# Gate decays computed inside the gated linear attention's input projection instead of in a stage behind it

## The diff under test

`decay_stage` is gone. Its parts stand in the projection stage:

- The weights of the two low-rank projections lie side by side (48 columns, a copy of the second 16 standing at column 32), so that one sequence of 24 products, in place of 48, makes both in one bank, at partitions 0 and 32.
- The gate product has 17 rows: the bias is a row of the weights against a row of ones. Four of them (direction 0) follow the slices 2 to 5 of chunk 0, four (direction 1) those of chunk 1, each into a bank of its own.
- VectorE takes m = min(z, 0) and u = 2m - z out of the bank (that is -|z|); ScalarE takes the exponential and the logarithm of u between its own splits; VectorE subtracts u from m in the next chunk.
- The modulation pieces per slice beside chunks 1 to 5 change from 1, 2, 2, 2, 1 to 1, 1, 2, 2, 2, and the places of the products that reduce them move accordingly. The row that holds a reduced sum is single in place of double.
- The five tables are loaded in the projection stage.
- The decays of the two directions lie in two places in memory, and `gla_stage` reads them there.

The rest of the diff only follows these moves in `gla_stage` and the list of stages.

```diff
@@ -1692,8 +1692,16 @@
 
 
 QR, KR, VR, GT = LO, LO + XT * HALF, LO + XT * HALF + NT * HALF, LO + XT * HALF + NT * HALF + NT * D
-LR, WG = GT + XT * D, GT + XT * D + 2 * HALF
-GDEC = HI + 4 * D
+LR, WG = GT + XT * D, GT + XT * D + HALF
+GU = WG + HALF
+DECAY_AT = (XR + XT * D, BIAS)
+GTAB = HI + 8 * D
+assert GU + NT * HALF <= KEEP and GTAB + 10 * P <= BIAS
+
+
+def gla_tables(f):
+    c0 = GTAB
+    return f(c0, 2, 2, P), f(c0 + 4 * P, 2, P), f(c0 + 6 * P, 2, P), f(c0 + 8 * P, P), f(c0 + 9 * P, 2, CHUNK)
 
 
 def gla_project_stage(T):
@@ -1704,23 +1712,32 @@
     hT = T.r(HI, 2, KD, NT * P)
     w = T.r(MOD, 2, KD, HALF)
     q, k_, v, gate = f(QR, XT, HALF), f(KR, NT, HALF), f(VR, NT, D), f(GT, XT, D)
-    lrT, w_lr, w_lr2 = f(LR, 2, HALF), f(MOD + 8 * D, KD, 2 * RANK), T.r(MOD + 8 * D + KD * 2 * RANK, 2, KD, 2 * RANK)
+    lrT, w_g, u = f(LR, HALF), f(WG, HALF), f(GU, NT, HALF)
+    decay = [f(at, NT, HALF) for at in DECAY_AT]
+    w_lr, w_lr2 = f(MOD + 8 * D, KD, 3 * RANK), T.r(MOD + 8 * D + KD * 3 * RANK, 2, KD, 3 * RANK)
+    tm, end_x, end_c, all16, low_half = gla_tables(f)
     dests = [(q, 0, XT), (k_, 0, NT), (v, 0, NT), (v, HALF, NT), (gate, 0, XT), (gate, HALF, XT)]
-    acc, bias, row = f(GATE2, 2, HALF), f(GATE2 + 2 * HALF, 2, HALF), f(HI + 8 * D, 2, HALF)
-    assert HI + 9 * D <= BIAS
+    acc, bias, row = f(GATE2, 2, HALF), f(GATE2 + 2 * HALF, 2, HALF), f(MOD + 8 * D + 3 * KD * 3 * RANK, HALF)
     ones, silu = f(KEEP + K_ONE, P), f(KEEP + K_SILU, 2, KD)
     rows_of_w = T.slot(2).rearrange("p (h k) n -> p h k n", h=2)
 
     pieces = [(m, k) for m in range(len(GLA_SUMS)) for k in range(KD)]
-    beside = {1: 1, 2: 2, 3: 2, 4: 2, 5: 1}
-    total_at = {(1, 1): 0, (1, 5): 1, (2, 1): 2, (2, 5): 3, (3, 1): 4, (3, 5): 5, (4, 1): 6, (5, 1): 7}
-    kept_by = {2: 2, 3: 4}
+    beside = {1: 1, 2: 1, 3: 2, 4: 2, 5: 2}
+    total_at = {(1, 1): 0, (2, 1): 1, (2, 5): 2, (3, 1): 3, (3, 5): 4, (4, 1): 5, (4, 5): 6, (5, 1): 7}
+    kept_by = {2: 1, 3: 3}
+
+    gate_at = {(0, 2): (0, 0), (0, 3): (0, 1), (0, 4): (0, 2), (0, 5): (0, 3), (1, 2): (1, 0), (1, 3): (1, 1), (1, 4): (1, 2), (1, 5): (1, 3)}
+
+    def gate_bank(d, n):
+        return (2, 3, 6, 7)[n] if d == 0 else n
+
     with ExitStack() as ctx:
         (lr_landed, lr_high, lr_low, proj_done, proj_evac, lr_done, w_high, w_low, w_used, zeroed,
-         sum_step, half_used, acc_ready, sum_psum, sum_kept, row_stored0, row_stored1) = T.sems(
+         sum_step, half_used, acc_ready, sum_psum, sum_kept, row_stored0, row_stored1, gate_landed, tab_landed, z_psum, z_ready, u_out, ln_out, ln_taken) = T.sems(
             ctx, "lr_landed", "lr_high", "lr_low", "gproj_done", "gproj_evac", "lr_done", "gw_high", "gw_low", "gw_used",
             "g_zeroed", "g_sum_step", "g_half_used",
-            "g_acc_ready", "g_sum_psum", "g_sum_kept", "g_row_stored0", "g_row_stored1")
+            "g_acc_ready", "g_sum_psum", "g_sum_kept", "g_row_stored0", "g_row_stored1", "gate_landed", "g_tab_landed", "z_psum", "z_ready",
+            "u_out", "ln_out", "ln_taken")
         half_landed, bias_landed, row_stored = T.half_landed, T.bias_landed, (row_stored0, row_stored1)
         with nc.Block() as block:
             @block.gpsimd
@@ -1740,26 +1757,51 @@
 
             @block.sync
             def _(sp):
-                sp.dma_start(w_lr, t["gla_w_in"][0][:, 6 * HALF:].rearrange("(k p) n -> p k n", p=P)).then_inc(lr_landed, 16)
-
+                for to, cols in ((slice(0, 2 * RANK), slice(6 * HALF, 6 * HALF + 2 * RANK)), (slice(2 * RANK, 3 * RANK), slice(6 * HALF + RANK, 6 * HALF + 2 * RANK))):
+                    sp.dma_start(w_lr[:, :, to], t["gla_w_in"][0][:, cols].rearrange("(k p) n -> p k n", p=P)).then_inc(lr_landed, 16)
+
+                for d in range(2):
+                    at = 32 * d
+                    sp.dma_start(w_g[at:at + RANK, :], t["gla_w_gate"][0, d]).then_inc(gate_landed, 16)
+                    sp.dma_start(w_g[at + RANK:at + RANK + 1, :], t["gla_b_gate"][0, d:d + 1, :]).then_inc(gate_landed, 16)
+                    sp.dma_start(lrT[at + RANK:at + RANK + 1, :], t["k_ones"][0:4, :].rearrange("(a r) n -> a (r n)", a=1)).then_inc(gate_landed, 16)
+                T.load_chunks(sp, ("in", 1, 2), {("in", 1, j): [(w_low, KD * (j + 1))] for j in range(6)})
+                for to, name in ((tm.rearrange("p a b n -> p (a b n)"), "k_sums"), (end_x.rearrange("p a n -> p (a n)"), "k_ends"),
+                                 (end_c.rearrange("p a n -> p (a n)"), "k_ends_ctx"), (all16, "k_all"),
+                                 (low_half.rearrange("p a n -> p (a n)"), "k_low")):
+                    sp.dma_start(to, t[name]).then_inc(tab_landed, 16)
                 T.load_chunks(sp, ("out", 1, 1), {("in", 1, j): [(w_low, KD * (j + 1))] for j in range(6)})
-                sp.wait_ge(lr_landed, 16)
+                sp.wait_ge(lr_landed, 32)
+                sp.wait_ge(tab_landed, 80)
 
             @block.tensor
             def _(pe):
                 pe.wait_ge(lr_low, 1)
                 parts = ((0, 0), (1, 0), (0, 1))
-                for d in range(2):
-                    for k in range(KD):
-                        for m, (a, b) in enumerate(parts):
-                            ins = pe.matmul(ps[0:RANK, 4 + d, :], w_lr2[:, a, k, d * RANK:(d + 1) * RANK], hT[:, b, k, :],
-                                            start=(k == 0 and m == 0), stop=(k == KD - 1 and m == 2))
+                for k in range(KD):
+                    for m, (a, b) in enumerate(parts):
+                        ins = pe.matmul(ps[0:3 * RANK, 4, :], w_lr2[:, a, k, :], hT[:, b, k, :],
+                                        start=(k == 0 and m == 0), stop=(k == KD - 1 and m == 2))
                 ins.then_inc(lr_done, 1)
+
+                def gate(d, n):
+                    if (d, n) == (0, 0):
+                        pe.wait_ge(gate_landed, 96)
+                        pe.wait_ge(proj_evac, 1)
+                    if (d, n) == (1, 0):
+                        pe.wait_ge(proj_evac, 2)
+                    if (d, n) == (1, 3):
+                        pe.wait_ge(sum_kept, 1)
+                    rows = slice(32 * d, 32 * d + RANK + 1)
+                    pe.matmul(ps[:, gate_bank(d, n), :], lrT[rows, n * P:(n + 1) * P], w_g[rows, :], start=True, stop=True).then_inc(z_psum, 1)
+
                 for c in range(6):
                     if c == 1:
-                        pe.wait_ge(proj_evac, 1)
+                        pe.wait_ge(z_ready, 4)
                     if c >= 2:
                         pe.wait_ge(proj_evac, c)
+                    if c == 2:
+                        pe.wait_ge(z_ready, 8)
                     if c in kept_by:
                         pe.wait_ge(sum_kept, kept_by[c])
                     for k in range(KD):
@@ -1769,6 +1811,8 @@
                                 ins = pe.matmul(ps[:, 4 * (c % 2) + n, :], hT[:, b, k, n * P:(n + 1) * P], w[:, a, k, :],
                                                 start=(k == 0 and m == 0), stop=(k == KD - 1 and m == 2))
                         ins.then_inc(w_used, 1)
+                        if (c, k) in gate_at:
+                            gate(*gate_at[c, k])
                         if (c, k) in total_at:
                             i = total_at[c, k]
                             pe.wait_ge(acc_ready, i + 1)
@@ -1788,15 +1832,29 @@
                         act.activation(w[:, 0, k, :], T.chunk(("in", 1, c))[:, k, :], ACT.Copy).then_inc(w_high, 1)
                         if c >= 1 and k >= 2 and (c - 1, k - 1) in total_at:
                             keep(total_at[c - 1, k - 1], c - 1)
+                        if (c, k) in ((1, 5), (3, 1)):
+                            exponentials(c // 2)
+                        if (c, k) in ((1, KD - 1), (3, 3)):
+                            logarithms(c // 2)
+
+                def exponentials(d):
+                    for n in range(NT):
+                        act.wait_ge(z_ready, NT * d + n + 1)
+                        act.activation(u[:, n, :], u[:, n, :], ACT.Exp).then_inc(u_out, 1)
+
+                def logarithms(d):
+                    for n in range(NT):
+                        act.wait_ge(u_out, NT * d + n + 1)
+                        act.activation(u[:, n, :], u[:, n, :], ACT.Ln, bias=1.0).then_inc(ln_out, 1)
 
                 def keep(i, c):
                     _, j = GLA_SUMS[i]
                     act.wait_ge(sum_psum, i + 1)
-                    if i >= 2:
-                        act.wait_ge(row_stored[i % 2], 16 * (i // 2))
-                    act.activation(row[0:1, i % 2, :], ps[0:1, 3 if c % 2 else 7, :], ACT.Copy).then_inc(sum_kept, 1)
+                    if i >= 1:
+                        act.wait_ge(row_stored[(i - 1) % 2], 16 * ((i - 1) // 2 + 1))
+                    act.activation(row[0:1, :], ps[0:1, 3 if c % 2 else 7, :], ACT.Copy).then_inc(sum_kept, 1)
                     act.wait_ge(sum_kept, i + 1)
```

(52 more changed lines are left out.)

## What the kernel has to compute

```python
def log_decay(lr, d):
    z = (lr @ w_gate[d] + b_gate[d]).astype(jnp.float32)
    return heads(jax.nn.log_sigmoid(z) / C_TAU, C_HEADS, C_DK)

q, k, v, gate, lf, lb = jnp.split(h @ w_in, cuts, axis=-1)   # lf, lb: 16 columns each (RANK)
# (q, k, v, gate, log_decay(lf, 0), log_decay(lb, 1)) for x and for ctx, then for each head and direction
gc = jnp.cumsum(g, axis=3)                                   # within chunks of 64 tokens
k_to_end = kc * jnp.exp(g_end - gc)
a = (qc * jnp.exp(gc - g_mid)) @ (kc * jnp.exp(g_mid - gc)).T    # masked to the chunk's triangle
o = (qc * jnp.exp(gc)) @ s_start + a @ vc
# modulation of the layer: mx = silu(c) @ w_mod[1] + b_mod[1], six rows of 1024
```

## The kernel as it stood

| | |
|---|---|
| median of 3 runs | 1488.34 us |
| profiled execution's own time | 1486.74 us |
| its span | 1484.8 us |
| TensorE busy | 1212.3 us, 82% |
| VectorE busy | 896.9 us, 60% |
| ScalarE busy | 694.1 us, 47% |
| mean granted TensorE clock | 0.885 of full speed |

### Its profile

The page is one execution under the profiler, slowest core; times in us unless marked ns, Lnnn a source line. Parts: engine busy times, 40 slices in busy tenths (PEclk is TensorE's granted clock), DMA queues, the critical chain, the costliest instruction groups (busy, mean ns, idle before and its releaser), DMA issues. The chain is left out here.

```text
span 1484.8 us, 14504 instructions
## 1 busy us (share of the span) xinstructions
PE 1212.3 (82%) x5497; PEld 894.4 (60%) x5497; DVE 896.9 (60%) x1129; ACT 694.1 (47%) x825; POOL 109.0 (7%) x83
## 2 busy tenths in 40 slices
PE   4999977996945899999970699769672899999990
PEld 2777753564435788888850387635332688888870
DVE  1532136443245898888844576455524698888872
ACT  3422234352032677777742233342202677777761
POOL 0000001110002011000002011000001010000001
PEclk9999987897965999999985699959895899999995
DMA  9654246220057899999916567620009689999933
GB/s 374 237 199 177 107 183 250 86 100 3 0 190 282 301 397 408 415 417 415 384 43 228 186 216 268 213 74 1 4 22 385 245 355 412 414 416 414 408 136 113
DMA packets 67134, 351.86 MB, mean 237 GB/s; under 512 B 9908, under 2 KB 14132, under 8 KB 50676
## 3 DMA queue, kind: packets, MB, share of 16 engines
q1 hardware_dynamic: 49830, 294.05, 50.6%
q0 software_dynamic: 10944, 39.87, 7.3%
q10 hardware_dynamic: 6290, 17.00, 2.9%
HBM read 326.19 MB, written 24.71 MB: 236 GB/s over the span
## 5 line engine op out<-in xcount | busy, mean ns | idle before, releaser
L1355 PE MATMUL ps<-upper_split,low_split 128*128 128x512 f32 x1536 | 378.4, 400 | 17.3 <-DVE low_split L1491 12.4
L1355 PEld LDWEIGHTS ps<-upper_split,low_split 128*128 128x128 f32 x1536 | 292.6, 193 | 81.1 <-DVE low_split L1491 14.5
L1481 DVE TENSOR_TENSOR upper_split<-upper,upper_split 128x2048 fp32r<-128x2048 f32 x96 | 215.1, 2286 | 17.7 <-ACT upper_split L1424 17.5
L1481 DVE TENSOR_TENSOR ring_split<-ring,upper_split 128x2048 fp32r<-128x2048 f32 x92 | 206.3, 2286 | 18.1 <-ACT upper_split L1424 18.0
L1424 ACT ACTIVATE upper_split<-upper 128x2048 fp32r<-128x2048 f32 x96 | 178.6, 1908 | 61.4 <-PE ps L1355 53.3
L1424 ACT ACTIVATE upper_split<-ring 128x2048 fp32r<-128x2048 f32 x92 | 171.2, 1908 | 64.1 <-PE ps L1355 64.1
L486 PE MATMUL ps<-upper_split 128*128 128x512 f32 x576 | 139.1, 400 | 6.3 <-DVE upper_split L592 3.3
L486 PEld LDWEIGHTS ps<-upper_split 128*128 128x128 f32 x576 | 109.0, 191 | 37.9 <-issue 10.8
L1150 POOL DMA_INDIRECT low<-h_rows,keep x32 | 58.1, 1814 | 783.1 <-PE ps L1384 424.1
L1769 PE MATMUL ps<-upper_split 128*128 128x512 f32 x432 | 103.0, 397 | 0.0
L1363 PE MATMUL ps<-ring_split,low_split 128*128 128x512 f32 x384 | 95.2, 390 | 3.3 <-DVE ring_split L1481 3.3
(11 more groups left out here) (260 smaller groups left out, 1448.8 us busy)
## 6 DMA issues: line engine op xcount, KB each, us to landing
ring<-moe_w SPq DMA_DIRECT2D x48, 2048.0 KB, 10.4
upper<-moe_w SPq DMA_DIRECT2D x48, 2048.0 KB, 10.8
ring<-w_mod SPq DMA_DIRECT2D x14, 2048.0 KB, 7.8
expert_rows<-low ACTq DMA_DIRECT2D x32, 512.0 KB, 10.2
ring<-w_mod POOLq DMA_DIRECT2D x16, 1024.0 KB, 6.3
ring<-gla_w_in SPq DMA_DIRECT2D x6, 2048.0 KB, 10.6
ring<-att_w_in SPq DMA_DIRECT2D x5, 2048.0 KB, 8.1
upper<-mod_rows SPq DMA_DIRECT2D x3, 1536.0 KB, 8.2
```

The costliest lines, as they stand in the source:

```text
L1355: ins = pe.matmul(ps[:, bank, :], tokens[:, part, k * P:(k + 1) * P], high[:, piece * HALF:(piece + 1) * HALF], start=(part == 0 and first ...
L1481: dve.tensor_tensor(low_slot(T, m)[:, at], raw_slot(T, m)[:, at], high_slot(T, m)[:, at].bitcast(F32), ALU.subtract).then_inc(S.w_low, 1)
```

## Timing with the edit

The kernel now needs 1.6% less time.

| | before | changed |
|---|---|---|
| first comparison, median | 1487.16 us (4 runs) | 1461.90 us (4 runs, 1461.61 to 1466.97) |
| second comparison, same two kernels, median | 1486.79 us (8 runs, 1481.40 to 1490.47) | 1466.02 us (4 runs, 1464.72 to 1467.39) |
| ratio, first | | 0.9838 (95% interval 0.9823 to 0.9853) |
| ratio, second | | 0.9863 (0.9834 to 0.9891) |

The change makes the kernel faster. The first comparison says 25.3 us; the second 20.8.

A forecast was written before the change was run, and what follows sets the result against it. The prediction took the stage as bound by TensorE. Its terms, 31.7 + 4.5 - 7 - 1.5 - 6, gave 21.7 us less: 1466.5 us, range 1459 to 1475.

The forecast's parts named there:

- The removed stretch: Between the projection's last main product and attention's transposes: 33.2 us without large products, all but about 1.5 removed, saving 31.7 us.
- The halved low-rank products: Ahead of the main products: 48 to 24 products saves 5.5 us, less 1 for the weights' second load, net 4.5.
- The gate products: Eight gate products now among TensorE's main products, at 0.86 us each in steady sequence, give back 7 us.
- a wait on the fourth gate: Second chunk's preparation, VectorE 17 us of work against 14.5 beside the short first chunk: the wait costs 1.5 us.
- The four switches of ScalarE's function tables: In the projection, ScalarE's four table loads fit in its slack, at no cost.
- the 24 operations of VectorE: VectorE's added gate operations in the projection, about 0.69 us each; eight fall in the second chunk's preparation.
- The wait for the sums near the end: Last chunk's preparation: VectorE's 8 splits and 16 sums, 17.5 us beside about 13 on TensorE, give back 6 us.
- The rival of the prediction: Last chunks: sums at transfer pace, second direction's gates holding chunks; stall some 28 us, not 7.5; about 1489 us; no separate chance.

## Looking back

### Why the prediction was right, and which of its terms were off

The forecast was 1466.5 us, within 1459 to 1475, and faster; measured were 1461.9 us against 1487.2. The direction, the range and the mechanism held. Its sum was 21.7 us; the stretches of the traces that the change touches give about 20, and the two measurements 25.3 and 20.8. The prediction took the change well and the first measurement less so. Part of the closeness is luck: what the change gives back on TensorE is 18.9 us and not the 14.5 foreseen (8.5 for the gates, 6 for the sums), and 2.9 us more of gain than foreseen made up for most of it.

**The main cause of the gain is that the 33.3 us without a main product, between the end of the projection and the first transpose of the attention stage, shrank to 1.4 us, while the gate work inside the projection cost only 10 to 11 us of TensorE's time.** With the decay arithmetic alone put back into a stage of its own, and all else of the change kept, the kernel took 1477.45 us against 1466.02 beside it: 11.4 us, more than half of the 20.8 us that the changed kernel had gained there. Of the 11.4, 10.7 us lie in the stretches that this alters. The early loads, with the clock that their waits had cost, account for the other 12 of the 33.3 us.

- **The removed stretch, predicted 31.7 us.** Measured 31.9. Over a third of it is not the arithmetic. With the loads early the separate stage still stands for 21.1 us of the 33.3; the other 12 are 4.3 us of waiting for gate weights, 4.3 for the tables of constants, and 3.7 of a lower TensorE clock behind the first of these waits: a gate came every 1.71 us instead of 1.32, and the last one reached VectorE 14.1 us after the first product's start instead of 10.4. (With the low-rank products alone halved, and so with the same wait, it was 12.6 us, so this third part is not of one size.) With the table loads alone put back the kernel took 1471.86 us, 5.8 more than the changed one. The wait for the gate weights was not put back alone; its size is read from the trace.
- **The halved low-rank products, predicted 4.5 us net.** Measured 6.0 us less product time (13.6 to 7.6) and 1.0 us more of waiting for the weights. That part alone, on the kernel before, gave 4.9 us (1484.98 to 1480.07; the interval is 0.9 to 8.5).
- **The gate products, predicted 7 us, with 1.5 for a wait on the fourth gate.** This step was undersized and in part wrong. The wait did not come. The 0.86 us per product was misread: the row of 12 records in 10.6 us of the kernel before (10.6 / 12 is 0.88) has two records for each product, at a granted clock of 0.50, so it shows some 1.7 us per product there. At the full clock fp32 products in steady sequence do stand 0.86 us apart (in the attention stage, 973.47 and 974.33 us), but here each took 1.05 us in its place among the main ones, and the slice behind each was some 0.2 us longer. Without the gate work the main products took 116.6 us against 126.8 to 127.3, so its cost is 10 to 11 us where 8.5 were foreseen. The four switches of ScalarE's function tables cost nothing, as forecast, and neither did the 24 operations of VectorE, which the 1.5 us were for.
- **The wait for the sums near the end, predicted 6 us.** Measured 8 to 9: the main products took 107.9 us before, and 115.9 to 116.6 with the sums moved and no gate work beside them. With the sums shared among the chunks as before and all gate work kept, the main products fell from 126.8 to 127.3 us down to 119.5, and the kernel took 1457.77 us. The cause was the one named, 16 pieces of sums beside a chunk of two token tiles, fed by loads that VectorE waits for. The waits themselves grew by 5 to 6 us (7.2 to 7.9 in place of 2.0), which is the 6 foreseen. The term left out the clock: after the 6.3 us wait the granted clock was 0.50 for 5 us, and 24 products took 7.75 us where 24 took 6.04 before it. This move of the sums was a loss within a change that gained, and VectorE had the room at the old places. The rival of the prediction, a stall of 28 us with the second direction's gates holding the chunks, did not come: in the two traces of the changed kernel no wait of TensorE among the main products was over 6.4 us, and none was for a gate. (By its own terms it gives 1466.5 + 28 - 7.5 = 1487 us, not 1489.)
- **Not in the sum: the stage behind.** The attention stage up to the next output projection took 79.9 to 80.2 us in place of 82.1, as its first transposes no longer start at the lower clock (1.94 us in place of 3.68).
- **Not the change's: some 5 us of layer 0.** In the first trace of the changed kernel layer 0's attention ran through 260 to 270 us at full clock, in every other trace, of either kernel, at half. That is before any altered instruction. Its first output-projection product came at 351.9 us there and at 357.4 to 359.6 us in seven others; by the first low-rank product the lead over the second trace was still 4.7 us. This is why the first measurement shows 25.3 us and the second 20.8. Only one run of the first measurement has a trace. Two others are likely to have had the same full clock, from their times and mean granted clocks (1461.6 and 1462.0 us at 0.897 to 0.899, as the traced one at 0.899); the fourth, 1467.0 us at 0.895, is like the second measurement (0.893 to 0.896). What decides between the two is not shown.

By stretches, the changed kernel's second trace less the trace before: -0.5 for layer 0, +1.0 up to the low-rank products (the longer wait for their weights), -6.0 for these, +18.9 for the main products, -31.9 between them and the first transpose, -2.2 for the stage behind and 0.0 for the rest, -20.7 us in all. Without layer 0's part and the rest it is -20.2.

### What to carry to other kernels

A short stage of dependent work between two long ones can cost its whole length, its stage change and loads, and a fallen TensorE clock in it and behind it (33.3 us here, of which 12 were loads and clock); look for an engine with slack in the stage before, and price what stays on TensorE by its spacing among the other products, not in steady sequence. Do not bundle a rebalancing with it unless the trace asks for it: here the move of the sums to the last chunk's preparation, beside a short chunk, gave back 7 to 8 us. Before a difference is put down to a change, line up the traces at an instruction ahead of it: here some 5 us of the first measurement came from code that is the same in both.

### What the runs showed of the hardware

- TensorE's granted clock took its lower level (0.50, 1.2 GHz) or its upper one (1.00, 2.4 GHz) for the same 10 us of the same code, from one execution to another, after a stretch in which the engine was busy 2.37 of 5 us in the one and 2.47 in the other; it moved layer 0's output projection by 6.5 us and the first low-rank product by 4.7 us between two traces of one kernel. The Trainium skill, page "TensorE: Matmul & The Clock Gate", section "Part 1: The HAM clock gate", has that "the default state is throttled, and activity releases the throttle", and that how many products run slowly when a kernel starts can vary from run to run of one kernel; here it varied in the middle of one. The traces agree: after idle times of 5.9 us and more ahead of the transposes TensorE was at the lower level each time (granted 0.50, 16 of them in 3.45 to 3.68 us, against granted 1.00 and 1.94 us after 1.43 us of idle time).
- ScalarE's switch from copies to the exponential cost 1.3 us in all:

```profile
853.44 0.63 ACT L1832 ACTIVATE upper_split<-ring 128x512 fp32r<-128x512 f32 x1 [2.00 <-PE ps L1811]
854.08 1.28 ACT L1843 ACT_TABLE_LOAD   x1
855.38 1.15 ACT L1843 ACTIVATE low<-low 128x512 f32<-128x512 f32 x2
```

  The Trainium skill, page "ScalarE: Activation LUTs", section "What ACT_TABLE_LOAD costs", gives 1283 ns for the load and another 1380 ns of drain for each switch. The load agrees; of the drain this trace has nothing, as the activation behind starts 0.02 us after the load ends. The measurement decides.
